# The LRU roots of a hybrid decoder layer: one square-root pass instead of a logarithm and an exponential

### Which function is being tuned?

```python
def rg_lru(u, w_a, b_a, w_i, b_i, lam):
    r = sigmoid(u @ w_a + b_a)          # per head of 128
    i = sigmoid(u @ w_i + b_i)
    log_a = -8.0 * r * softplus(-lam)
    a = exp(log_a)
    mult = sqrt(-expm1(2.0 * log_a))    # = sqrt(1 - a*a)
    bx = mult * (i * u)
    h[t] = a[t] * h[t-1] + bx[t]        # associative scan over the sequence

# GLA, the other user of the logarithm
log_alpha = log_sigmoid(g_lr @ w_g2 + b_g) / 16.0   # cumulative sums, then exp(cum), exp(-cum)
```

### What does the change do?

Logarithm and exponential of each half become one square root, sqrt(0.25 - 0.25 a^2), with the same scale and bias. Both halves' roots are issued together, after the copies of the gate's low rank (`glr_copy`) and of the first channel pair (`u_copy`), ahead of the GLA exponential and logarithm. The semaphore between logarithm and exponential goes away. Consumers are unchanged.

```diff
@@ act_program
-            def lru_ln(t, half):
+            def lru_root(t, half):
                 hs = slice(4 * half, 4 * half + 4)
                 e.wait_ge(a_lsq, 2 * t + half + 1)
-                e.activation(out=Lm[:, hs, :], in_=Lm[:, hs, :], func=AF.Ln, scale=-0.25, bias=0.25).then_inc(a_ln, 1)
-
-            def lru_root(t, half):
-                hs = slice(4 * half, 4 * half + 4)
-                e.wait_ge(a_ln, 2 * t + half + 1)
-                e.activation(out=Lm[:, hs, :], in_=Lm[:, hs, :], func=AF.Exp, scale=0.5).then_inc(a_ms, 1)
+                e.activation(out=Lm[:, hs, :], in_=Lm[:, hs, :], func=AF.Sqrt, scale=-0.25, bias=0.25).then_inc(a_ms, 1)
@@ order of ScalarE's work
             for t in range(NT + 1):
-                if t:
-                    lru_ln(t - 1, 0)
                 if t < NT:
                     glr_copy(t)
                     u_copy(t, 0)
                 if t:
                     lru_root(t - 1, 0)
+                    lru_root(t - 1, 1)
                 if t < NT:
                     z_exp(t)
                     z_ln(t)
                     u_copy(t, 1)
-                if t:
-                    lru_ln(t - 1, 1)
-                if t < NT:
                     qx(t, 0)
-                if t:
-                    lru_root(t - 1, 1)
-                if t < NT:
                     qx(t, 1)
                     decays(t)
                     u_cast(t, 0)
```

More of the change, by code:

```diff
@@ L135, in build @@
         p_cs, d_u, a_ub, d_liu, d_mul, d_scan, d_hst = sem("p_cs"), sem("d_u"), sem("a_ub"), sem("d_liu"), sem("d_mul"), sem("d_scan"), sem("d_hst")
-        a_tr, a_la, a_lsq, a_ln, a_ms = sem("a_tr"), sem("a_la"), sem("a_lsq"), sem("a_ln"), sem("a_ms")
+        a_tr, a_la, a_lsq, a_ms = sem("a_tr"), sem("a_la"), sem("a_lsq"), sem("a_ms")
         y_lru, a_sg, a_sgt = sem("y_lru"), sem("a_sg"), sem("a_sgt")
```

### What does the profiler show before the change?

One profiled execution on the slowest core, in us unless ns is written; L12 is line 12 of the kernel. 1 busy time (PEld: TensorE's weight loads), 2 busy tenths in 40 slices (PEclk: granted clock), 3 DMA queues, 4 the chain that ended last, 5 costly groups with the idle time before them and its releaser, 6 DMA issues.

```text
span 1268.0 us, 24517 instructions; the slowest of 8 cores (1258.1 to 1268.0 us)
## 1 busy us (share of the span) xinstructions
PE 965.4 (76%) x7104; PEld 644.4 (51%) x7104; DVE 849.4 (67%) x1358; ACT 790.0 (62%) x1490; POOL 675.0 (53%) x1035
## 2 busy tenths in 40 slices
PE   0000579797979798897989797989798897989775
PEld 0000357474656556473747464656556473747452
DVE  1121165868686786768786778677786868786773
ACT  1333277585766767685858586767767685858570
POOL 0000093929293756567483929384756667483811
PEclk9999798898999999898989899999999898989897
DMA  7995201011111102020302011120111020202010
GB/s 235 338 318 194 83 1 35 1 65 37 35 67 35 68 34 67 9 93 1 101 2 91 11 52 51 35 67 35 67 35 67 18 85 1 100 1 85 1 67 33
DMA packets 19299, 86.30 MB, mean 68 GB/s; under 512 B 2001, under 2 KB 2146, under 8 KB 18146
## 3 DMA queue, kind: packets, MB, share of 16 engines
q1 hardware_dynamic: 19170, 84.75, 20.0%
HBM read 67.96 MB, written 16.78 MB: 67 GB/s over the span
## 4 chain that ended last, share of the span: by engine, by line
PE 47%; issue 18%; POOL 16%; DMA 8%; ACT 5%; DVE 5%; DVEq 0%; POOLq 0%; SPq 0%; ACTq 0%
PE pb L354 19%; PE pb L217 17%; POOL Lu L1031 5%; DMA stg<-w_in 4%; POOL lt L1034 4%; POOL Lu L1043 3%; PE pb L229 2%; POOL SG L1065 2%; DVE Lm L745 2%; DMA stg<-w_out 2%; ACT ht L468 1%; PE ptb L343 1%; POOL UH L1044 1%; DVE Lu L733 1%; DMA stg<-w_mem_kv 1%
## 5 line engine op out<-in xcount | busy, mean ns | idle before, releaser
L217 PE MATMUL pb<-ht,W 128*128 128x256 bf16 (+1 forms) x3712 | 432.4, 274 | 15.5 <-ACT ht L468 15.5
L217 PEld LDWEIGHTS pb<-ht,W 128*128 128x128 bf16 (+1 forms) x3712 | 358.6, 98 | 73.2 <-issue 28.7
L354 PE MATMUL pb<-W,SG 128*128 128x512 bf16 x1024 | 246.9, 398 | 46.1 <-POOL SG L1065 40.0
L354 PEld LDWEIGHTS pb<-W,SG 128*128 128x128 bf16 x1024 | 102.3, 102 | 167.8 <-issue 69.9
L1050 POOL TENSOR_SCALAR SS<-SS 128x1 f32<-128x1 f32 x64 | 12.2, 191 | 288.5 <-ACT HB L463 287.2
L1031 POOL TENSOR_SCALAR Lu<-lur,PV 128x256 f32<-128x256 f32 x128 | 93.0, 732 | 135.9 <-ACT lur L490 111.3
L229 PE MATMUL pb<-W,ht 128*128 128x512 bf16 x512 | 148.0, 441 | 0.0
L733 DVE SCALAR_TENSOR_TENSOR Lu<-lur,PV,Lu 128x256 f32<-128x256 f32 x128 | 89.9, 741 | 62.3 <-POOL Lu L1043 62.3
L751 DVE TENSOR_TENSOR_SCAN Lm<-La,HST,Lm 128x256 f32<-128x256 f32 x128 | 112.6, 910 | 0.3 <-DVE Lm L745 0.3
L1043 POOL TENSOR_TENSOR Lu<-Lu,lt 128x256 f32<-128x256 f32 x128 | 109.3, 872 | 0.0
L260 PE MATMUL pb<-Lub,WA 128*128 128x256 bf16 x128 | 36.7, 293 | 85.6 <-ACT PR L543 68.9
(11 more groups left out here) (126 smaller groups left out, 1812.1 us busy)
## 6 DMA issues: line engine op xcount, KB each, us to landing
xl<-x SPq DMA_DIRECT2D x64, 512.0 KB, 4.9
stg<-w_in SPq DMA_DIRECT2D x8, 2312.0 KB, 11.9
out<-xl SPq DMA_DIRECT2D x32, 512.0 KB, 2.6
stg<-w_out SPq DMA_DIRECT2D x4, 2048.0 KB, 10.9
stg<-w_mem_kv SPq DMA_DIRECT2D x2, 2048.0 KB, 10.8
MX<-mem SPq DMA_DIRECT2D x2, 512.0 KB, 7.8
FGB<-fgb SPq DMA_DIRECT2D x1, 512.0 KB, 5.2
stg<-wa SPq DMA_DIRECT2D x1, 512.0 KB, 5.9
```

The costliest lines, as they stand in the source:

```text
L217: m = e.matmul(out=PB[b][0:width, off:off + T], lhsT=W1[:, dc, col:col + width], rhs=HT[t % 2][:, dc, :], start=(dc == 0), stop=(dc == 7))
L354: m = e.matmul(out=PB[b][:, :], lhsT=SG[:, fc, j * 128:(j + 1) * 128], rhs=W2[:, fc, nh * 512:(nh + 1) * 512], start=(fc == 0), stop=(fc = ...
```

### How long did it take before?

| | before |
|---|---|
| time, median of 3 runs | 1270.63 us (1270.58 to 1272.23) |
| profiled execution | 1269.52 us, span 1268.0 us on the slowest core |
| spans of the 8 cores | 1258.1 to 1268.0 us |
| PE busy | 965.4 us (76%) |
| DVE busy | 849.4 us (67%) |
| ACT busy | 790.0 us (62%) |
| POOL busy | 675.0 us (53%) |
| chain that ended last | PE 47%, issue 18%, POOL 16%, DMA 8%, ACT 5%, DVE 5% |

### What did the forecast say?

A chain of waits from TensorE's projection through GpSimd's convolutions and VectorE to the LRU outputs bounds a tile, not ScalarE. Tiles about nothing, tail 1.1 us less: 1270.6 - 1.1 = 1269.5, rounded to 1270 us, range 1258 to 1283.

### Did it help?

Run time stayed within half a per cent, up by 0.47%.

The changed kernel took 1277.4 us (median of 5 runs, 1273.65 to 1279.07) against 1270.63 us for the kernel before, run beside it. The ratio of the mean times is 1.0047, with a 95% interval of 1.0025 to 1.0069: slower by half a per cent, and clear of noise. The profiled execution took 1273.65 us, with spans of 1268.6 to 1272.1 us on the eight cores.

What follows compares the result with a forecast made beforehand.

Steps and rivals of the forecast that it cites:

- Step 1: ScalarE, each tile: 32 logarithms go (33.7 us), 16 table loads come (20.5 us); 13 us less busy, mostly off the path.
- Step 2: Start of a tile: GLA logarithm 3.2 us later, VectorE's dependent work too; its 3.82 us idle absorbs this, 0.6 us remains.
- Step 3: All 16 tiles: with the lateness absorbed by VectorE's idle time, they should cost about nothing.
- a slower end: Shifted VectorE work meets GpSimd's convolution or exceeds 0.6 us left; 0.8 us lost per tile, 1283 us; slower had chance 0.32.
- a faster end: Shorter TensorE idle before later gate products keeps clock up; 0.5 us gained per tile, 1262 us; faster had chance 0.30.
- Step 4: Tail: load, logarithm and root stand on the path; one pass of 1.07 us goes.

### Why was the prediction wrong?

The prediction was 1270 us, about as long as the kernel before; the changed kernel took 1277.4 us, and its ratio to the kernel before is 1.0047. The time lies inside the range of 1258 to 1283 us, but 0.68 of the chance was on no change or a gain, and the one way to a loss that was named is not the one that happened.

**The main cause.** Each tile has eight gate products of the LRU, small matmuls that wait for ScalarE's cast of two convolved channel groups, and later the output projection, which waits for GpSimd's LRU output. ScalarE's later work at the start of a tile moves TensorE's idle time from a place where it costs little to the start of the output projection, where it costs clock. Before the change TensorE idled 4.33 us ahead of the third LRU gate product and 1.95 us ahead of the output projection; after it, 0.11 and 3.87 us. After the longer wait the granted clock falls to 1.2 GHz at the first of the projection's matmuls, in all of 112 tiles instead of 43, and the way from there to the next tile's input takes 31.35 us on average instead of 30.59. With the wait filled by 16 matmuls on constants the changed kernel took 1255.04 us, and on the same chip the kernel before took 1268.33 us, and 1259.82 filled with 8 such matmuls: where no output projection starts at 1.2 GHz, the changed kernel is the faster one.

**The sum.** The mean span of the cores rose from 1263.23 to 1270.48 us, by 7.25. By stretches: 14 tiles at +0.61 us are +8.6; the tail, from the last input on, is -0.45; the start and the first tile are -0.6 and -0.3. Each of the 14 tiles is +0.76 us from the output projection on and -0.15 us ahead of it.

**Step 1, the table loads: right.** It was said that the root needs a table of its own, that 16 loads of 1.28 us come and 32 passes go, and that ScalarE is busy 13 us less. 15 loads came, 19.2 us; ScalarE's busy time fell by 10.5 us. The Trainium skill, page "ScalarE: Activation LUTs", section "Table sets: the hidden batching unit", lists the square root in another set than exponential and logarithm; the trace agrees, with three loads in a tile instead of two. That page's section "What ACT_TABLE_LOAD costs" gives 1283 ns for the load and some 1380 ns of drain on top, about 2.66 us for a switch. The trace agrees with the first figure and not with the sum: the load starts at 624.36 and the root behind it at 625.65, 1.29 us for the whole switch.

**Step 2, the GLA logarithm 3.2 us later, absorbed by 3.8 us of VectorE's idle time: right as far as it went.** The logarithm came 3.25 us later, VectorE's second pair of conv steps started at the same place in the tile, and the output projection could start 0.15 us earlier than before. What the step left out is the first pair: its cast moved with the logarithm, from 14.53 to 17.75 us into the tile. The chain that ended last shows it too. In the changed kernel it goes through the GLA scans, that cast and the first gate product instead of through GpSimd's first convolutions, and GpSimd's share of it falls from 16% to 8%; its length to the output projection hardly changed.

**Step 3, "the 16 tiles should cost about nothing": this failed.** The term was put at 0 and measured 0.61 us a tile, 8.6 us in 14 tiles. It was concluded from the path to the output projection alone, as if the projection itself took the same time whenever it starts. TensorE was off that path and so was left out. But the same lateness made TensorE wait 3.01 instead of 1.10 us for the first gate product, and in return it hardly had to wait at the third one. It was then early at the output projection, and what failed is the assumed length of the stretch behind that start: 31.35 instead of 30.59 us.

**The rivals.** For a slower end the prediction had VectorE's moved work colliding with GpSimd's convolutions, or outgrowing the 0.6 us that remained, 0.8 us in each tile. The size was near (0.61 us) by luck, for the mechanism was another: the path that it meant became 0.15 us shorter. For a faster end it had the right place and the wrong end of it: less idle time ahead of the later gate products would keep the clock up. It did. The eight matmuls behind the third gate product took 1.89 us instead of 3.41. But the path hardly goes through them: the output projection waits mostly for GpSimd (40.0 of the 46.1 us of idle time ahead of it before the change, 73.1 of 73.1 after), so what TensorE gained there (2.07 us by its last instruction ahead of the projection, 34.54 to 32.47) became idle time, and cost the clock of the matmuls that are on the path. It was never asked what a TensorE that is done earlier does next.

**Step 4, the tail one pass shorter, -1.07 us: right.** From the last input on the kernel is 0.45 us shorter (means over the cores): 0.55 us longer up to the end of the last input projections, a stretch with an output projection in it, and 1.00 us shorter behind that, where the pass is gone.

**What was tested for the cause.** The kernel before, with three small square roots of a constant put in to make the GLA part late, took 1275.95 us: a late GLA part gives the loss with the old roots in place, the cast at 17.10 us and all 112 output projections started at 1.2 GHz. With the square roots put behind the GLA logarithm the kernel took 1276.36 us; the cast of the first conv pair was still 3.3 us late there (17.81 against 14.53 us into the tile), so it cannot tell the third table load from the lateness. No run had the square roots, with their three loads, and an early cast. The run made late has additional loads too. That a load costs nothing beyond the lateness that it makes is therefore argued, from the way to the output projection, which is shorter in both, and not shown.

The Trainium skill, page "TensorE: Matmul & The Clock Gate", section "HAM oscillation — how this bites in real kernels", tells of a kernel in which waits between bursts of matmuls put each next burst back to half the clock. By that rule the trace agrees: 3.87 us of idle time ahead of the output projection, then 31.35 us to the next input instead of 29.90 us with that time filled.

### What carries over to other kernels?

When work off the critical path is moved, ask where the idle time of TensorE goes with it: idle time that slows the matmuls behind it is cheap where what waits for them has time to spare, and dear where they set the end. An engine that finishes early ahead of a wait has gained nothing, and on TensorE it may lose the clock of the next matmuls, as here. Compare the idle time ahead of, and the duration of, the first matmuls on the path, tile by tile; and where such a wait can't be removed, some matmuls on constants, into a PSUM bank that is overwritten next, were worth 0.75% to the kernel before (ratio 0.9925) and 1.5% to the changed one (1.0047 to 0.9896).

### What did the runs show of the hardware that was not expected?

- The mean granted clock does not rank the kernels. The kernel before had 0.940 to 0.945 on its cores and a mean span of 1263.2 us; the one made late by three small square roots had 0.957 to 0.960 and 1271.7 us. It spent less time at 1.2 GHz (106 us on a core against 143), but more of it behind the start of the output projection: 3.05 us in a tile against 1.31.
- The tile settled at one length. Before, 67 of 112 tiles take 66.9 to 67.25 us and 43 take 68.5 to 69.1 us; changed, made late, or with the roots behind the logarithm, 99 to 109 of 112 tiles take 68.2 to 68.5 us. Why the length settles there was not tested.
- The same clock drop can cost next to nothing. In the tile shown of the changed kernel the eight 512-column matmuls behind a wait of 3.05 us for the first conv cast took 3.11 us; in one of the kernel made late, behind a wait of 2.24 us, they took 1.89 us. Yet the way from the input to the output projection is 36.97 us in the one kernel and 36.89 us in the other (means of 112 tiles).
